# Token rows copied between the roots, the norm stage's VectorE order changed, the second rows turned later, and the last expert and last norm in halves

## The edit

1. The product of the scale row with the norm's gains (VectorE, `mod[4D:5D]`) is made before the second half of the turned rows `mh`; the four weight splits of xo1 follow each other, and the first expert's early splits 2 and 3 come behind the gated row of t = 0.
2. The high copy of each token's rows (ScalarE) is made directly after that token's turned rows, and the low copy (VectorE) around the low parts of the second turned rows; before, all four copies came after both roots and, on VectorE, after the first expert's first hidden rows.
3. The second token's pairs `v.2` and `v.3` are turned beside blocks 5 and 6 of the first expert's product with t = 0; before, at blocks 0 and 4.
4. The wait for free banks ahead of xo0 is dropped.
5. The last expert is done by token halves: silu, gate, turning and copies for t = 0 while TensorE multiplies t = 1; its down products, the sums spread back, and the weighing and adding go by token and by 512 columns.
6. The last norm takes its squares in halves of 512 columns, its root on ScalarE and the reciprocal on VectorE, as the norm stage does; GpSimd scales the first half's sum only. The last token's scaling and store are in two halves of 512 columns.

The diff, with most of its unchanged lines left out:

```diff
@@ -59,7 +59,7 @@
-JOBS += [("v.0", D, EPS, 2, 1), ("v.1", D, EPS, 2, 1), ("fin.0", D, EPS, 1, 1), ("fin.1", D, EPS, 1, 1)]
+JOBS += [("v.0", D, EPS, 2, 1), ("v.1", D, EPS, 2, 1), ("fin.0", D, EPS, 2, 1), ("fin.1", D, EPS, 2, 1)]
@@ -213,6 +213,7 @@
+    order += [(f"moe{N_EXP - 1}b", "dve")]
@@ -632,6 +633,8 @@
+        fin_half = sem("first_halves_of_last_squares_scaled")
+        fin_root = sem("last_roots_ready")
@@ -850,10 +853,10 @@
-            for t in range(NT):
-                sp.wait_ge(xn_ready, 3 * NT + t + 1)
-                sp.dma_start(out_d[:, t, :], xn[:, t, :]).then_inc(stored, 16)
-            sp.wait_ge(stored, 16 * NT)
+            for number, (t, c) in enumerate(((0, slice(0, D)), (1, slice(0, W)), (1, slice(W, D)))):
+                sp.wait_ge(xn_ready, 3 * NT + number + 1)
+                sp.dma_start(out_d[:, t, c], xn[:, t, c]).then_inc(stored, 16)
+            sp.wait_ge(stored, 16 * 3)
@@ -1019,10 +1022,10 @@
-            pool.wait_ge(v_root, NT)
-                pool.nop().then_inc(rstd_ready, 1)
-            norm_jobs("fin.0", "fin.1")
+                pool.wait_ge(sq_act, jobs[f"fin.{t}"][5] - 1)
+                pool.tensor_scalar(ss(f"fin.{t}", 0), ss(f"fin.{t}", 0), 1.0 / D, EPS, ALU.mult, ALU.add)\
+                    .then_inc(fin_half, 1)
@@ -1536,16 +1539,20 @@
             split_to(u_next + 4)
             act.wait_ge(v_half, 2)
             half_square(1, 0)
+            def token_rows_hi(t):
+                act.wait_ge(v_rows, 2 * t + 2)
+                act.activation(xn_hi[:, t, :], xn[:, t, :], ACT.Copy).then_inc(rows_hi_ready, 1)
             root(0)
             rows_hi("v", 0)
+            token_rows_hi(0)
             root(1)
             act.activation(st("route", 30, 1), st("neg_half", 0, 1), ACT.Silu)
             rows_hi("v", 1)
+            token_rows_hi(1)
             split_to(u_next + 6)
             unit_at[0] = u_next
-            act.wait_ge(xn_ready, 3 * NT)
-            for t in range(NT):
-                act.activation(xn_hi[:, t, :], xn[:, t, :], ACT.Copy).then_inc(rows_hi_ready, 1)
             def first_silu(t):
                 if t == 0:
@@ -1632,7 +1639,7 @@
-            for p in range(1, N_EXP):
+            for p in range(1, N_EXP - 1):
@@ -1641,16 +1648,38 @@
-                if p + 1 < N_EXP:
+                if p + 2 < N_EXP:
+            for t, name in enumerate(("moe15", "moe15b")):
+                if t == 0:
+                    act.wait_ge(first_rows, 7)
+                else:
+                    act.wait_ge(used, gate_up_unit(N_EXP - 1) + 4)
+                act.activation(act_s[:, t, :], lin[:, t, 0:EW], ACT.Silu).then_inc(silud, 1)
+                if t == 1:
+                    act.activation(st("route", 30, 1), ones[:, :], ACT.Sqrt)
+                act.wait_ge(turned, TURNS[name][0] + 1)
+                c = slice(t * P, (t + 1) * P)
+                act.activation(b_hi[:, 0:2, c], turn[:, 0, :].rearrange("p (k n) -> p k n", k=2)[:, :, c], ACT.Copy)\
+                   .then_inc(turn_hi, 1)
-                act.wait_ge(x_ready, 3 * NT + t + 1)
-                squares(f"fin.{t}", [x[:, t, :]])
+                for n in range(2):
+                    act.wait_ge(x_ready, 3 * NT + 2 * t + n + 1)
+                    act.wait_ge(sq_act, sq_at[0])
+                    sq_at[0] += 1
+                    act.activation(act_junk[:, 0:W], x[:, t, n * W:(n + 1) * W], ACT.Square,
+                                   accum_out=ss(f"fin.{t}", n)).then_inc(sq_act, 1)
+                act.wait_ge(sq_act, sq_at[0])
+                act.wait_ge(fin_half, t + 1)
+                act.activation(rstd("fin", t), ss(f"fin.{t}", 1), ACT.Sqrt, scale=1.0 / D, bias=ss(f"fin.{t}", 0))\
+                   .then_inc(fin_root, 1)
@@ -2318,6 +2347,10 @@
             merge_rows("do1", gate2, 1)
             dve.nop().then_inc(evac["dve"], 1)
             split_to(u_next + 4)
+            dve.wait_ge(rows_in[0], 32)
+            dve.wait_ge(freed["act"], TURNS["ad9"][2])
+            step.mark(dve.scalar_tensor_tensor(out=mod[:, 4 * D:5 * D], in0=mod[:, 4 * D:5 * D], scalar=1.0,
+                                               in1=rows[:, 0, :], op0=ALU.add, op1=ALU.mult))
             rows_lo("mh", 1, 0.5)
             unit_at[0] = u_next
@@ -2332,21 +2365,15 @@
             dve.wait_ge(half_rows, 1)
             gated_rows(0, 0, v_half)
-            dve.wait_ge(rows_in[0], 32)
-            dve.wait_ge(freed["act"], TURNS["ad9"][2])
-            step(dve.scalar_tensor_tensor(out=mod[:, 4 * D:5 * D], in0=mod[:, 4 * D:5 * D], scalar=1.0,
-                                          in1=rows[:, 0, :], op0=ALU.add, op1=ALU.mult))
             step.mark(gain_v(0, 0))
-            split_to(u_next + LEAD + 2)
-            early_split(2)
-            split_to(u_next + LEAD + 3)
+            u_next = BLOCKS["MOE"][1]
+            split_to(u_next)
             dve.wait_ge(used, BLOCKS["xo1"][1])
             gated_rows(0, 1, v_half)
             dve.nop().then_inc(evac["dve"], 1)
-            u_next = BLOCKS["MOE"][1]
-            split_to(u_next)
+            early_split(2)
+            step.mark(gain_v(1, 0))
             early_split(3)
-            step.mark(gain_v(1, 0))
             def token_rows_lo(t):
@@ -2379,7 +2406,9 @@
             modulated_v(1)
             unit_at[0] = u_next
             dve.nop().then_inc(evac["dve"], 1)
+            token_rows_lo(0)
             rows_lo("v", 1)
+            token_rows_lo(1)
             split_to(u_next + 6)
             silus = [2 * N_FFN]
@@ -2398,8 +2427,6 @@
                                   b_hi[:, 0:2, c].bitcast(F32), ALU.subtract).then_inc(freed["dve"], 1)
             first_hidden(0)
-            for t in range(NT):
-                token_rows_lo(t)
             def per(v, n):
@@ -2591,18 +2618,30 @@
+            for t in range(NT):
+                silus[0] += 1
+                dve.wait_ge(silud, silus[0])
+                gate = gates_p[:, N_EXP * t + WORK[N_EXP - 1]:N_EXP * t + WORK[N_EXP - 1] + 1]
+                dve.scalar_tensor_tensor(out=hid[:, t, :], in0=act_s[:, t, :], scalar=gate, in1=lin[:, t, EW:2 * EW],
+                                         op0=ALU.mult, op1=ALU.mult).then_inc(hid_ready, 1)
+                first_turn_lo(t)
+            halves = (slice(0, W), slice(W, D))
-                dve.wait_ge(y_done, t + 1)
-                weighted(t, y_bank[t], mod[:, 5 * D:6 * D])
-                step.wait()
-                dve.tensor_tensor(x[:, t, :], x[:, t, :], xn[:, t, :], ALU.add).then_inc(x_ready, 1)
-            dve.wait_ge(x_ready, 4 * NT)
+                for n, c in enumerate(halves):
+                    dve.wait_ge(y_done, 2 * t + n + 1)
+                    step(dve.tensor_tensor(xn[:, t, c], y_bank[t][n], mod[:, 5 * D + n * W:5 * D + (n + 1) * W],
+                                           ALU.mult))
+                    dve.tensor_tensor(x[:, t, c], x[:, t, c], xn[:, t, c], ALU.add).then_inc(x_ready, 1)
+            dve.wait_ge(x_ready, 3 * NT + 2 * NT)
-                wait_norm(f"fin.{t}")
-                dve.scalar_tensor_tensor(out=xn[:, t, :], in0=x[:, t, :], scalar=rstd("fin", t), in1=rows[:, 1, :],
-                                         op0=ALU.mult, op1=ALU.mult).then_inc(xn_ready, 1)
+                dve.wait_ge(fin_root, t + 1)
+                step(dve.reciprocal(rstd("fin", t), rstd("fin", t)))
+                for c in (slice(0, D),) if t == 0 else halves:
+                    dve.scalar_tensor_tensor(out=xn[:, t, c], in0=x[:, t, c], scalar=rstd("fin", t), in1=rows[:, 1, c],
+                                             op0=ALU.mult, op1=ALU.mult).then_inc(xn_ready, 1)
@@ -2709,7 +2748,8 @@
             def turned_block(name, label, *rows_from, first_done=None):
-                bank_free(name)
+                if name != "xo0":
+                    bank_free(name)
                 def high(part, t):
                     if part % 2 == 0:
@@ -3365,8 +3405,8 @@
                         pe.wait_ge(early_lo, 2 * half + 2)
                         for k in range(4):
                             kt = 4 * half + k
-                            if (t, k) == (0, 2 * half):
-                                turn_v(2 + half)
+                            if (t, half) == (0, 1) and k in (1, 2):
+                                turn_v(1 + k)
                             if t == 0:
                                 i = gate_up_rest(t, u, half, k)
                             else:
@@ -3481,6 +3521,18 @@
+                        if p == N_EXP - 1 and (t, half) == (0, 1):
+                            i.then_inc(first_rows, 1)
+                        if p == N_EXP - 1 and (t, half) == (1, 0):
+                            last_turn(0)
+            def last_turn(t):
+                pe.wait_ge(hid_ready, N_FFN + N_EXP + 1 + t)
+                for k in range(2):
+                    at = k * S + t * P
```

(46 more changed lines are left out.)

## The program it belongs to

```python
h = h + g1 * ((ga * y_ret + gb * y_dsa) @ w_o)             # "xo0", "xo1": 512 columns each
u2 = modulate(rmsnorm(h, norm_ffn_g), sh2, sc2)            # the norm stage, "v"
h = h + g2 * hier_moe(u2, ...)                             # 16 experts
return rmsnorm(h, norm_final_g)                            # "fin"

# hier_moe, t = u2 as 256 token rows; two experts of one group per token
gates = route(t @ w_group_router, t @ w_expert_router)
a, b = t @ w1[e], t @ w3[e]
hid = silu(a) * b * gates[:, e]
y = sum over e of hid @ w2[e]
```

## Where the time went without the edit

| what | value |
|---|---|
| median of 3 runs | 960.09 us (958.33 to 960.14) |
| the profiled execution | 959.05 us, span 957.2 us |
| TensorE busy | 914.3 us, 96% of the span |
| VectorE, ScalarE busy | 690.8 us, 529.1 us |
| chain that ended last | PE 72%, DVE 16%, ACT 7% |
| TensorE busy, 720 to 730 us | 10.00 of 10 us |
| 730 to 740, 740 to 750, 750 to 760 us | 8.75, 8.02, 8.15 of 10 us |
| 760 to 938 us | 176.90 of 178 us |
| 938.4 to 947.5 us | 8.37 of 9.10 us |
| granted TensorE clock, 700 to 947.5 us | 1.00 |
| first operation of the routing on VectorE | 757.34 us |
| last matmul ends | 947.45 us |

### Its profile

How to read it: one execution, slowest core, us unless ns; L and a number is a source line. 1 busy time by engine, 2 the same in 40 slices (tenths; PEclk the granted TensorE clock), 3 DMA queues, 4 the chain that set the end, 5 groups by cost and what they waited for, 6 DMA issues and landing times.

```text
span 957.2 us, 12770 instructions
## 1 busy us (share of the span) xinstructions
PE 914.3 (96%) x4391; PEld 739.0 (77%) x4391; DVE 690.8 (72%) x956; ACT 529.1 (55%) x848; POOL 241.4 (25%) x227
## 2 busy tenths in 40 slices
PE   7999999899999999999989999998999899999995
PEld 5887777678786888888868898686777688888774
DVE  5858588657667578777776444799988687886773
ACT  6656756665346444444455457554664485675651
POOL 4686056389712011111017201014100000000001
PEclk9999999999999999999999999999999999999998
DMA  8656755535664989999536658342462195997951
GB/s 268 200 164 198 258 172 172 203 132 176 205 217 144 309 284 308 318 303 323 179 123 206 196 145 277 110 154 89 164 216 89 41 311 186 328 338 242 317 215 45
DMA packets 117255, 199.19 MB, mean 208 GB/s; under 512 B 6434, under 2 KB 64994, under 8 KB 116946
## 3 DMA queue, kind: packets, MB, share of 16 engines
q1 hardware_dynamic: 111296, 176.78, 56.1%
q0 software_dynamic: 5904, 21.72, 6.9%
HBM read 197.41 MB, written 2.62 MB: 209 GB/s over the span
## 4 chain that ended last, share of the span: by engine, by line
PE 72%; DVE 16%; ACT 7%; issue 3%; DMA 1%; POOL 1%; SPq 0%; ACTq 0%; DVEq 0%; POOLq 0%
PE lin L2615 17%; PE lin L2617 17%; PE lin L2616 17%; DVE w_lo L1676 4%; PE turn L2805 3%; PE sco L2615 2%; PE sco L2617 2%; PE sco L2616 2%; PE lin L2703 1%; ACT w_hi L1054 1%; PE lin L2704 1%; PE lin L2694 1%; DVE stat L1842 1%; ACT probs L1203 1%; ACT idk_t L1185 1%
## 5 line engine op out<-in xcount | busy, mean ns | idle before, releaser
L1676 DVE TENSOR_TENSOR w_lo<-raw,w_hi 128x1024 fp32r<-128x1024 f32 x220 | 282.6, 1296 | 129.5 <-ACT w_hi L1054 127.1
L1054 ACT ACTIVATE w_hi<-raw 128x1024 fp32r<-128x1024 f32 x220 | 229.9, 1059 | 105.5 <-PE lin L2617 77.9
L2615 PE MATMUL lin<-w_hi,a_hi 128*128 128x512 f32 (+2 forms) x592 | 234.1, 395 | 1.6 <-DVE w_lo L1676 1.6
L2617 PE MATMUL lin<-w_hi,a_lo 128*128 128x512 f32 (+2 forms) x592 | 227.6, 384 | 0.0
L2616 PE MATMUL lin<-w_lo,a_hi 128*128 128x512 f32 (+2 forms) x584 | 224.1, 384 | 0.0
L2615 PEld LDWEIGHTS lin<-w_hi,a_hi 128*128 128x128 f32 x592 | 111.4, 188 | 27.8 <-DVE w_lo L1676 3.6
L2617 PEld LDWEIGHTS lin<-w_hi,a_lo 128*128 128x128 f32 x592 | 111.3, 188 | 22.8
L2616 PEld LDWEIGHTS lin<-w_lo,a_hi 128*128 128x128 f32 x584 | 110.0, 188 | 20.0
L916 POOL TENSOR_SCALAR stat<-stat 128x2 f32<-128x2 f32 (+1 forms) x29 | 7.7, 266 | 405.5 <-ACT idk_t L1185 345.6
L963 POOL TENSOR_SCALAR rows<-rows,c_col 128x1024 f32<-128x1024 f32 x16 | 49.1, 3068 | 2.2 <-POOL mod L964 1.5
L982 POOL DMA_DIRECT2D arena<-in_w_ada_dram x32 | 16.9, 528 | 123.9 <-DVE mod L1777 123.4
(11 more groups left out here) (506 smaller groups left out, 1860.1 us busy)
## 6 DMA issues: line engine op xcount, KB each, us to landing
raw<-in_w_in_dram SPq DMA_DIRECT2D x76, 512.0 KB, 4.1
arena<-in_w_ada_dram POOLq DMA_DIRECT2D x32, 512.0 KB, 6.0
mod<-in_w_exp_down_dram SPq DMA_DIRECT2D x28, 512.0 KB, 5.8
raw<-in_w_ffn_gate_dram SPq DMA_DIRECT2D x22, 512.0 KB, 5.2
raw<-in_w_ffn_up_dram SPq DMA_DIRECT2D x22, 512.0 KB, 5.8
raw<-in_w_ffn_down_dram SPq DMA_DIRECT2D x22, 512.0 KB, 4.2
rows<-in_w_ada_dram SPq DMA_DIRECT2D x16, 512.0 KB, 4.5
raw<-in_w_o_dram SPq DMA_DIRECT2D x16, 512.0 KB, 4.3
```

The costliest lines, as they stand in the source:

```text
L1054: act.activation(w_hi[:, s, :], raw[:, s, :], ACT.Copy).then_inc(hi_ready, 1)
L1676: dve.tensor_tensor(w_lo[:, s, :], raw[:, s, :], w_hi[:, s, :].bitcast(F32), ALU.subtract)\
L2615: pe.matmul(dst, l_hi, r_hi, start=start, stop=False)
L2617: return pe.matmul(dst, l_lo, r_hi, start=False, stop=stop)
```

## Forecast, written ahead of the run

TensorE was taken to bound the kernel, so only its waits or work behind its last matmul could give time. Terms 3.4 + 0.9 + 1.9 + 0.2 = 6.4 us took 960.1 to 953.7 us, range 951.3 to 956.5.

## On the chip

Faster: a run takes 0.87% less time than it did.

The changed kernel took 952.96 us (median of 4, 952.05 to 953.46) where the kernel before took 960.12 us (median of 4, 958.33 to 961.53): a ratio of 0.9913, 95% interval 0.9897 to 0.9929. It is 7.2 us faster, against 6.4 us forecast. The profiled execution has a span of 950.4 us where the one of before has 957.2 us.

The account below looks back on a forecast made before the run.

Parts of the forecast that it names:

- The wait for free banks ahead of xo0: Ahead of xo0, before the 726 us where the forecast's look began: not named; token 0's root chain ends as before.
- VectorE's order in xo1: Norm stage: gains row earlier and splits together remove 1.2 us of w_lo waits, but TensorE waits later; counted as nothing.
- The second rows turned later: First expert's second half: turning the second rows there fills TensorE's 2.0 us wait, eight matmuls now running before them.
- The copies of the token rows: Ahead of the routing: copies leave VectorE's 2.35 us there for idle time; with the turning, logits start 3.4 us earlier.
- The expert stage: Behind the groups' matmul: TensorE is dense to 938 us, so 3.4 us should survive; late weights could make it slower.
- The last expert by token halves: Tail: turning the last expert by halves hides the second turn, its copy and the 0.7 us wait: 0.9 us.
- Behind the last matmul: Tail, VectorE's chain after the last matmul: halves cut it from 6.4 us to 4.5 us, 1.9 us less.
- The last store: End of the kernel: the smaller last store may give 0.2 us.

## Looking back

### Why the prediction was right, and where a step of it was not

The kernel got 7.2 us faster because TensorE, which sets the time, no longer stands still around the norm stage, and because less work is left behind its last matmul. Read from a common point in the traces, the span ends 6.99 us earlier: 5.19 us are won by the time the matmul for the groups starts (the first one of the routing that needs VectorE's group scores), 0.38 us in the expert stage and the last expert, 1.94 us between the last matmul and VectorE's last scaling, and 0.52 us are lost in the last store. With the norm stage's changes alone the kernel took 954.47 us, and its span ended 5.15 us earlier than before, so most of the gain is there. The last expert and the last norm were not put back one at a time; what each gave is read from the traces.

**The wait for free banks ahead of xo0.** The forecast looked at TensorE's waits from 726 us on only and put this one, which the change drops, at nothing without naming it; it also said that the chain that makes token 0's root ends as before. That step failed. TensorE waited 0.9 us for banks until 716.6 us. With it put back alone xo0 started 1.03 us later and the first expert 0.69 us later; with VectorE's old order and the wait dropped, the first expert started 1.07 us earlier than in the kernel before. It is the first link of the chain of the norm (xo0, the residual rows, the squares, the root), so the chain moved with it.

**VectorE's order in xo1.** The forecast was that making the four weight splits in a row and the row of gains earlier only moves TensorE's wait. In the changed kernel that is so: with the old order put back alone two waits of together 1.3 us for w_lo came back, one of 1.2 us at the turning of the first rows went, and the first expert's matmul moved by 0.04 us. A wait taken away ahead of another wait for the same chain gave nothing. It was not quite so while the wait for banks stood: there the new order started the first expert 0.34 us earlier than in the kernel before. So the 1.03 us won ahead of the first expert are 0.34 for the order and 0.69 for the dropped wait, or 1.07 for the dropped wait and nothing for the order, as one counts.

**The second rows turned later.** The forecast was that matmuls of the first expert fill the 2.0 us wait for the second token's scaled rows; measured 2.1 us between the first expert's first matmul and the router's (8.66 us before, 6.54 after). With the turning put back alone the wait of 2.00 us returned, and a fall of the granted clock behind it cost 1.6 us more.

**The copies of the token rows.** The forecast had 3.4 us for the start of the routing and 2.0 of them for the turning, which leaves 1.4 us for taking the low copies (2.35 us on VectorE) from in front of the routing. Measured were 2.04 us between the router's first matmul and the groups' (8.03 us before, 5.99 after), and with the copies put back alone the groups' matmul came 1.95 us later (and the clock fell behind it). The term was short by 0.6 us: TensorE also waited 0.6 us for ScalarE's copy of the router's result, which stood behind ScalarE's own two copies of 1.0 us each. I looked at the copies on VectorE and not at ScalarE's, though the wait of 0.6 us stood in the profile of the kernel before.

**The expert stage.** The forecast let the gain pass through it whole. That holds in the kernel with the norm stage's changes alone: 5.2 us at its start, 5.2 us at its end. In the profile of the changed kernel 0.6 us more were spent in waits ahead of experts' turnings (1.7 us for 1.1). But this wait came out between 1.0 and 3.1 us in kernels with the same code there, so it is not shown to be a cost of the change. Late weights are the likely cause and not tested: in the execution with 3.1 us ScalarE waited up to 2.2 us at a time for a load of the experts' up weights, in the others at most 1.7.

**The last expert by token halves.** Forecast 0.9 us. From the end of its gate and up products to the last matmul the stretch shrank from 8.99 to 7.78 us; some 0.25 us of that is a turning that moved ahead of it, which leaves 0.95 us. The wait of 0.7 us for b_hi is gone.

**Behind the last matmul.** Forecast 4.5 us where it had been 6.4; measured 4.50 us. Products, sums and squares by halves run beside the matmuls. Then token 0's scale of 1.29 us stands between, and token 1's root is ready when it ends.

**The last store.** Forecast 0.2 us less; measured 0.52 us more (3.83 us from the last scaling to the end of the span, for 3.31). With the token's 512 KB stored at once it was 4.05 us, and with the halves but VectorE's old order in xo1 it was 2.92. In the five profiles of 3.83 to 4.05 us one packet of the instruction queue runs as the stores end, and some packets of the last store end 0.7 to 0.9 us behind the rest; in the three of 2.92 to 3.39 us it doesn't. So the halves themselves may well have saved the 0.2 us, and the loss goes with that packet. No experiment shows that the packet is the cause, nor why it falls there. The Trainium skill, DMA: Bandwidth & Descriptors, section "Anatomy of one DMA — SWDGE (gpsimd) path", has most of a transfer's fixed 2 us in the confirmation of the last write, for transfers that GpSimd issues; these stores are issued by SyncE, and the traces show that the span ends 0.8 to 1.1 us after their last bytes have moved.

The forecast of 953.7 us was nearer to the measured 952.96 us than its terms deserved, and that is luck: two missing terms, 1.0 us for the banks and 0.6 us for ScalarE's copies, were partly offset by the store and by the weights' arrival.

### What to carry to other kernels

Look for waits of the bounding engine far ahead of the stage that is changed: one of 0.9 us at the head of a dependent chain was worth 0.7 to 1.1 us, while 1.2 us in the chain's shadow were worth nothing once that one was gone. Gains of two changes on one chain overlap, so put them back one at a time and together. Where an engine has to wait for a chain on others, put its independent work there; ten matmuls of 0.23 us each, moved ahead of the turning, filled 2.0 us. If copies are moved off a critical queue, count the queues of both engines that make them.

### What the runs showed of the hardware

In two kernels waits of a microsecond or two were followed by a fall of TensorE's granted clock, and so cost more than their length. With the second rows' turning put back, TensorE stood still for 1.2 us and, some 5 us later, for 2.0 us; then its granted clock read 0.73, 0.50 and 0.91 in the three stretches of 2 us that followed, that is down to 1.2 GHz, and 1.6 us went with it. With the copies put back, waits of 0.6 and 1.2 us were followed by 0.61 and 0.54, and again 1.6 us went. By the Trainium skill, TensorE: Matmul & The Clock Gate, section "What's actually happening", a monitor sets the array's clock by how busy it has been; the trace agrees with it in these two kernels, by the 0.50 and 0.54. In the profiled execution of the kernel before, waits of 2.0, 0.6 and 1.2 us brought no fall.

Whether it falls in some executions of one kernel and not in others can't be read from one profile each. The mean granted clock of a whole execution was 0.994 or less in 6 of 23 executions of the kernel before, in 4 of 10 with the turning put back, in 3 of 7 with the copies put back, and in none of 20 of the five other kernels, the changed one among them. With the copies put back the three at 0.992 or 0.993 took 956.4 to 958.6 us and the three at 0.997 took 953.4 to 954.5 us. A mean does not say where in the kernel the clock fell: the profiled execution with the turning put back had 0.996 with the fall in it, and that of the kernel before 0.994 with 1.00 from 700 us to the last matmul. The changed kernel varied by 1.4 us in 4 executions (952.05 to 953.46 us), the kernel before by 9.3 us in 23 (958.03 to 967.30 us); that fewer waits make it steadier is a guess from these, not shown.

Between VectorE's last write and the end of the span lay 2.92 to 4.05 us in eight profiles, and in the five longest of them, 3.83 us and up, a packet of the instruction queue ran as the last store ended.
